# Gathers of the PEER layer's peer_u rows: index read in place, gathers written out without a loop

## Chip, cores and metric

One core of one Trainium2 chip runs the whole program. The time is the device time of one execution in microseconds (us); the kernel before took 2363.63 us (median of 3 runs, 2360.97 to 2365.47).

## What is computed

One residual layer over 256 tokens of width 2048, all in float32: a token mixer (attention and retention), a cross-attention into 256 memory tokens, and a PEER channel mixer. The change lies in the last of these. For every token, 8 heads each select 16 of 16,384 experts, and an expert is one row of `peer_u` and one of `peer_v` (2048 floats, 8 KB each):

```python
q = (h @ w_q).reshape(b, s_len, PEER_HEADS, 2, PEER_QUERY_DIM // 2)
sc = einsum('bshpd,hpkd->bshpk', q, sub_keys)
# ... top 16 of 128 twice, top 16 of their 256 sums -> e_idx, gate = softmax(...)
act = einsum('tkd,td->tk', peer_u[ii], hh)      # ii: 128 experts of each token
w = gg * gelu(act)
out = einsum('tk,tkd->td', w, peer_v[ii])
```

## The kernel before

The program uses raw queues: each engine has one hand-written list of instructions and waits on semaphores. The tokens stand in two tiles of 128, one token to a partition. Up to about 905 us TensorE computes the mixer and the cross-attention. From then on there are four stretches.

**Routing (905 to 1191 us).** TensorE computes the expert scores. VectorE's `route` (two heads a call, one for each of the first two) turns them into columns of the tile `idx`, of 256 columns of 128 expert numbers: column n belongs to slot n of tile 0 for n under 128, of tile 1 above. Each call raises the semaphore `routed` by the heads done. Between the calls stand `dots` of one group each: eight dot products of L1122, each a single VectorE instruction over a gathered block of 128 rows of `peer_u` (128x2048 floats, 1.05 MB) and the tokens' own rows, with the result in one column of `acts`. Each dot raises `dotted` by one.

**Dots (1191 to 1772 us).** The remaining 24 of the 32 groups of eight dots follow one another on VectorE. Between the dots of groups 17 and later stand the 32 one-hot instructions of tile 0 (L1154), after every third dot, which feed ScalarE and TensorE with the work that spreads tile 0's weights over all experts.

GpSimd supplies these blocks. `gather` (L393) issues one indirect DMA, which fetches 128 rows by 128 indices. There are eight buffers (`urows`, NG = 8), so gather n has to wait until dot n-8 is done (`dotted` at n-7). `u_step` (from L399) waits for that, waits for the routing, waits for its own last copy (`idxu_staged`), copies the index column n+1 from `idx` to one of the 16 columns of `idx_u` (L410), and then issues gather n with the column that the step before had staged. The first 32 steps are written out; the other 224 are a loop of 14 rounds with 16 steps each, whose column number is a register value.

**Spreading (1772 to 1858 us).** VectorE, ScalarE and TensorE spread tile 1's weights; VectorE makes the one-hot tiles (L1154).

**Output (1858 to 2361 us).** GpSimd gathers the left halves of 256 blocks of `peer_v` rows (0.52 MB each, six buffers, written out without a loop, the index column read in place from the tile `half_idx`, which lies in `rope`), and VectorE adds each, weighted, to the result (L1206). The first six of these gathers are issued as soon as the last gather of `peer_u` is. Meanwhile SyncE loads all of the right half of `peer_v` in 128 pieces, and TensorE multiplies them with the spread weights (L1521).

Of the kernel before, what the change touches and what calls it, by code (L numbers as in the profile page):

```python
# [10 lines left out]
P = 128  # L11
TT = SEQ // P
# [5 lines left out]
TOPK = 16  # L18
# [11 lines left out]
SLOTS = PH * TOPK  # L30
NG = 8
GROUPS = SLOTS // NG
AHEAD = 4
# [31 lines left out]
def build(nc, x, mem, ln_mix_g, w_in, b_forget, fox_q_g, fox_k_g, ret_g, w_fox_up, w_ret_up, w_out,  # L65
          ln_mem_g, mem_g, w_mq, w_mkv, mem_q_g, mem_k_g, w_mo, ln_ffn_g, w_pq, sub_keys, peer_u, peer_v,
          t_ident, t_tri, t_mask, t_rope, t_decay, t_delta, t_iota, out):
    f32, u32 = mybir.dt.float32, mybir.dt.uint32
    ALU, ACT, AX = mybir.AluOpType, mybir.ActivationFunctionType, mybir.AxisListType
    ds = bass.ds  # L70

    with ExitStack() as ctx:
        def sb(name, shape, dt=f32):
            return ctx.enter_context(nc.sbuf_tensor(name, shape, dt))

        def sem(name):
            return ctx.enter_context(nc.semaphore(name))
# [37 lines left out]
        bst = sb("bn", [P, 4, 6])  # L115
        mv = sb("mean_var", [P, 4, 2])

        idx = sb("expert_idx", [P, TT * SLOTS + NG], u32)
        half_idx = rope[:, :, :, :].rearrange("p a t d -> p (a t d)").bitcast(u32)
        gate = sb("expert_gate", [P, TT * PH, TOPK])  # L120
        lx, le = (gate[:, TT * i:TT * i + TT, 0:8] for i in range(2))
        ibu = sb("idx_u", [P, 2 * NG], u32)
        acts = tri
        keys = vs[:, :, :, :].rearrange("p a b c -> p (a b c)")
        key_bits = keys[:, 256:512].bitcast(u32)
# [33 lines left out]
        urows = [late[:, 8192 + D * k:8192 + D * (k + 1)] for k in range(NG)]  # L159
# [70 lines left out]
        pq_done, pq_stored, scores_done, scores_read = (sem(n) for n in  # L230
            ("pq_done", "pq_stored", "scores_done", "scores_read"))
        sfin_ready, gexp, gate_ready, routed = (sem(n) for n in ("sfin_ready", "gexp", "gate_ready", "routed"))
        idxu_staged = sem("idxu_staged")
        scores1_stored = sem("scores1_stored")
        u_ready = [sem(f"u_ready{s}") for s in range(8)]
        vg_ready = [sem(f"vg_ready{k}") for k in range(NVG)]
# [140 lines left out]
        @block.gpsimd  # L377
        def _(pool):
            pool.wait_ge(fox_stored, 4)
            for h in range(RETH):  # L380
                if h >= 2:
                    pool.wait_ge(rdecayed, h - 1)
                pool.dma_start(pT[:, h % 2, :], t_decay[h]).then_inc(decay_in[h % 2], 16)  # L383
                if h == 1:
                    for t in range(TT):
                        pool.dma_start(memx[:, t, :], mem[0, t * P:(t + 1) * P, :]).then_inc(mem_in, 16)
            pool.wait_ge(rows_T, KT)
            pool.dma_start(keys_raw[:, :, :], sub_keys[0].rearrange("h q k d -> k (h q) d")).then_inc(keys_in, 16)
            pool.wait_ge(keys_T, 4)
            pool.dma_start(ffn_gain, ln_ffn_g[0:1, :].to_broadcast([P, D])).then_inc(ffg_in, 16)  # L390

            def gather(dst, table, index, done):
                pool.indirect_dma_start(out=dst, out_offset=None, in_=table,  # L393
                                        in_offset=bass.IndirectOffsetOnAxis(ap=index, axis=0)).then_inc(done, 16)


            def column(n):
                return idx[:, n:n + 1] if isinstance(n, int) else idx[:, ds(n, 1)]

            def u_step(n, j, i=None):  # L400

                if not isinstance(n, int) or n >= NG:
                    pool.wait_ge(dotted, n - (NG - 1))
                if not isinstance(n, int):

                    pool.wait_ge(routed, i + (2 if j == 15 else 1))
                elif j == 15:
                    pool.wait_ge(routed, n // 16 + 2)
                pool.wait_ge(idxu_staged, n + 1)
                pool.tensor_copy(ibu[:, (j + 1) % 16:(j + 1) % 16 + 1], column(n + 1)).then_inc(idxu_staged, 1)  # L410
                gather(urows[j % NG], peer_u[0], ibu[:, j:j + 1], u_ready[j % NG])

            pool.wait_ge(routed, 1)
            pool.memset(idx[:, TT * SLOTS:], 0)
            pool.tensor_copy(ibu[:, 0:1], idx[:, 0:1]).then_inc(idxu_staged, 1)
            for n in range(AHEAD * NG):
                u_step(n, n % 16)
            with pool.Fori(AHEAD * NG // 16, TT * SLOTS // 16) as i:
                for j in range(16):
                    u_step(16 * i + j, j, i)  # L420

            v_halves = peer_v[0].rearrange("e (h d) -> (e h) d", h=2)
            pool.wait_ge(half_ready, TT)
            for n in range(TT * SLOTS):
                if n >= NVG:
                    pool.wait_ge(vgathered, n - NVG + 1)
                c = n % TT * SLOTS + n // TT
                gather(vgath[n % NVG], v_halves, half_idx[:, c:c + 1], vg_ready[n % NVG])
# [341 lines left out]
        def _(dve):  # L770
# [331 lines left out]
            def shift_gates(t):  # L1102

                g, m = gate[:, t * PH:(t + 1) * PH, :], gsum[:, t * PH:(t + 1) * PH]
                st.link(V.tensor_copy(m, g[:, :, 0]))
                V.tensor_tensor(g, g, m.unsqueeze(2).to_broadcast([P, PH, TOPK]), ALU.subtract).then_inc(sfin_ready, 1)
# [72 lines left out]
            for j in range(4):  # L1179
                dots(AHEAD + j, 0)  # L1180
                dve.wait_ge(scores1_stored, 2 * j + 2)
                route(1, 2 * j, [scores1[:, 2 * j + q // 2, (q % 2) * NKEY:(q % 2 + 1) * NKEY] for q in range(4)])
            dve.sem_inc(routed, 1)
            shift_gates(1)
            divide_gates(1)
            dve.wait_ge(gate_ready, 2)
# [384 lines left out]
```

## Time and profile before

| | us |
|---|---|
| median of 3 runs | 2363.63 |
| the profiled execution's own time | 2363.04 |
| its span, first to last instruction | 2361.2 |
| VectorE busy, whole span | 1612.2 |
| GpSimd busy, whole span | 981.6 |
| gathers of peer_u on GpSimd (L393, 256) | 411.5 |
| index copies on GpSimd (L410, 256) | 304.8 |
| dots on VectorE (L1122, 256) | 581.8 |

PE is TensorE, PEld its weight loads, DVE VectorE, ACT ScalarE, POOL GpSimd, SP SyncE. L393 is line 393 of the kernel. In a row of a group, "out<-in xcount | busy us, mean ns | idle before" says what one instruction writes and reads, how often it ran, its busy time, and how long its engine had stood idle ahead of it, with the releaser. GpSimd's busy time includes the time in which a started instruction stands still. The last columns of a row of stretches are the granted TensorE clock, the mean busy share of the 16 DMA engines and what they moved in GB/s.

### The profile page before, as it was taken

The numbers are of one execution on the slowest core, as the hardware profiler recorded it, in microseconds if no ns is written. First come the engines' busy times: TensorE is split into PE (matmuls) and PEld (weight loads), VectorE is DVE, ScalarE is ACT, GpSimd is POOL, SyncE is SP. The second block draws the span as 40 slices with busy tenths as digits, with TensorE's granted clock in tenths as the row PEclk, the third lists the DMA queues.
The fourth block names the chain that finished last, engine by engine and source line by source line (L and its number), as shares of the span: only waits on it lengthen the run. The fifth ranks groups of instructions, "written<-read, shape, count | busy, mean of one in ns | idle before, by whom it ended". The sixth has DMA issues, their size and how long they took to land.

```text
span 2361.2 us, 17866 instructions
## 1 busy us (share of the span) xinstructions
PE 1529.0 (65%) x5970; PEld 1105.4 (47%) x5970; DVE 1612.2 (68%) x2021; ACT 574.6 (24%) x950; POOL 981.6 (42%) x786
## 2 busy tenths in 40 slices
PE   6999999999999879900000002222106899999990
PEld 5888778888888768800000002221005544444440
DVE  5564445555665555999987788888786666666668
ACT  5443455555544440000000002222106200000000
POOL 0000000000000004576679999999990244454446
PEclk9999999999999999955555555555556799999995
DMA  7554445555655536868679898899992499999999
GB/s 231 191 187 169 138 148 210 180 190 196 223 187 182 175 125 249 339 242 321 229 267 358 340 358 328 330 327 336 332 371 73 170 410 410 409 409 409 409 398 338
DMA packets 185651, 643.00 MB, mean 272 GB/s; under 512 B 23138, under 2 KB 23778, under 8 KB 151906
## 3 DMA queue, kind: packets, MB, share of 16 engines
q0 software_dynamic: 74944, 408.45, 45.4%
q1 hardware_dynamic: 108418, 233.42, 28.0%
q8 instruction: 47, 0.77, 0.1%
q10 hardware_dynamic: 2208, 0.07, 0.1%
q14 instruction: 34, 0.28, 0.0%
HBM read 639.80 MB, written 2.10 MB: 272 GB/s over the span
## 4 chain that ended last, share of the span: by engine, by line
PE 39%; DMA 17%; POOL 17%; DVE 14%; issue 11%; ACT 1%; POOLq 1%; DVEq 0%; ACTq 0%
PE ps L1247 31%; DMA late<-in_peer_v,rope 16%; POOL idx_u L410 11%; POOL late L393 6%; DVE late L1122 5%; PE ps L1461 2%; DVE resid L1206 2%; PE ps L1502 1%; ACT stage L744 1%; DMA gains<-in_ln_mix_g 1%; DVE stage L1154 1%; DVE late L1162 1%; DMA late<-in_peer_u,idx_u 1%; PE ps L1280 1%; PE ps L1269 1%
## 5 line engine op out<-in xcount | busy, mean ns | idle before, releaser
L1247 PE MATMUL ps<-weight_parts,rowsT_parts 128*128 128x512 f32 x3264 | 756.8, 392 | 1.4 <-DVE rowsT_parts L1034 1.4
L1247 PEld LDWEIGHTS ps<-weight_parts,rowsT_parts 128*128 128x128 f32 x3264 | 612.7, 189 | 129.5 <-issue 1.8
L1122 DVE CUSTOM_DVE_ANT_0 late<-late,normed 128x2048 f32<-128x2048 f32 x256 | 581.8, 2296 | 110.8 <-DMA late<-in_peer_u,idx_u 107.5
L782 DVE TENSOR_TENSOR weight_parts<-weight_ring,weight_parts 128x1024 fp32r<-128x1024 f32 x272 | 331.3, 1225 | 337.6 <-ACT weight_parts L444 336.8
L1521 PE MATMUL ps<-normed,late 128*128 128x512 f32 x1024 | 441.6, 594 | 1.1 <-issue 1.1
L1206 DVE SCALAR_TENSOR_TENSOR resid<-late,tri,resid 128x1024 f32<-128x1024 f32 x256 | 328.0, 1285 | 167.5 <-DMA late<-in_peer_v,rope 167.0
L393 POOL DMA_INDIRECT late<-in_peer_u,idx_u x256 | 411.5, 1607 | 40.3 <-POOL idx_u L410 38.3
L393 POOL DMA_INDIRECT late<-in_peer_v,rope x256 | 257.7, 1007 | 326.5 <-DVE resid L1206 309.1
L444 ACT ACTIVATE weight_parts<-weight_ring 128x1024 fp32r<-128x1024 f32 x272 | 287.0, 1061 | 374.0 <-PE ps L1247 371.2
L410 POOL COPY idx_u<-expert_idx 128x1 uint32 (+1 forms) x256 | 304.8, 1190 | 94.8 <-DVE tri L1122 93.8
L1521 PEld LDWEIGHTS ps<-normed,late 128*128 128x128 f32 x1024 | 195.5, 191 | 246.7 <-issue 246.7
L1483 PE MATMUL ps<-ident,head_v 128*128 128x128 f32 x4 | 1.3, 426 | 376.0 <-DVE head_v L1135 376.0
L383 POOL DMA_DIRECT2D att<-in_t_decay x8 | 4.5, 569 | 433.8 <-ACT resid L599 382.5
L1483 PEld LDWEIGHTS ps<-ident,head_v 128*128 128x128 f32 x4 | 0.7, 218 | 376.2 <-issue 376.2
L1502 PE MATMUL ps<-stage 128*128 128x128 f32 x256 | 61.6, 416 | 117.8 <-ACT stage L744 117.8
L1502 PE MATMUL ps<-att 128*128 128x128 f32 x256 | 64.5, 431 | 113.2 <-ACT att L744 113.2
L1502 PEld LDWEIGHTS ps<-stage 128*128 128x128 f32 x256 | 53.0, 307 | 126.8 <-ACT stage L744 126.8
L1502 PEld LDWEIGHTS ps<-att 128*128 128x128 f32 x256 | 55.2, 319 | 121.1 <-ACT att L744 121.1
L390 POOL DMA_DIRECT2D big<-in_ln_ffn_g x1 | 0.5, 546 | 244.6 <-PE ps L1392 244.6
L1461 PE MATMUL ps<-big,weight_ring 128*128 128x256 f32 x416 | 90.8, 379 | 0.0
L1461 PEld LDWEIGHTS ps<-big,weight_ring 128*128 128x128 f32 x416 | 78.9, 190 | 10.4
L1488 PE MATMUL ps<-ident,tri 128*128 128x128 f32 x2 | 0.9, 475 | 121.4 <-DVE tri L1146 121.4
(213 smaller groups left out, 995.4 us busy)
## 6 DMA issues: line engine op xcount, KB each, us to landing
weight_ring<-in_w_in SPq DMA_DIRECT2D x88, 1024.0 KB, 4.9
normed<-in_peer_v SPq DMA_DIRECT2D x128, 512.0 KB, 6.8
weight_ring<-in_w_out SPq DMA_DIRECT2D x16, 1024.0 KB, 5.1
weight_ring<-in_w_peer_q SPq DMA_DIRECT2D x13, 1024.0 KB, 5.6
weight_ring<-in_w_mkv SPq DMA_DIRECT2D x8, 1024.0 KB, 5.0
weight_ring<-in_w_fox_up SPq DMA_DIRECT2D x8, 1024.0 KB, 5.0
weight_ring<-in_w_ret_up SPq DMA_DIRECT2D x8, 1024.0 KB, 5.0
weight_ring<-in_w_mq SPq DMA_DIRECT2D x4, 1024.0 KB, 5.2
```

The source lines that it names most:

```text
L393: pool.indirect_dma_start(out=dst, out_offset=None, in_=table, in_offset=bass.IndirectOffsetOnAxis(ap=index, axis=0)).then_inc(done, 16)
L410: pool.tensor_copy(ibu[:, (j + 1) % 16:(j + 1) % 16 + 1], column(n + 1)).then_inc(idxu_staged, 1)
L444: nc.scalar.activation(ws[:, 0, n % NRING], raw[:, n // 2 % NRING, n % 2 * KU:(n % 2 + 1) * KU], ACT.Copy).then_inc(hi_ready, 1)
L744: nc.scalar.activation(hot[q % NHOT][:, 0, k, :], hot[q % NHOT][:, 0, k, :], ACT.Copy, scale=wT_of[t][:, n:n + 1]).then_inc(hot_scaled, 1)
L782: V.tensor_tensor(ws[:, 1, n % NRING], raw[:, n // 2 % NRING, n % 2 * KU:(n % 2 + 1) * KU], ws_hi[:, n % NRING], ALU.subtract).then_inc(lo ...
L1122: V.tensor_tensor_reduce(out=urows[k], in0=urows[k], in1=hh[:, tile, :], scale=1.0, scalar=0.0, op0=ALU.mult, op1=ALU.add, accum_out=acts[ ...
L1154: V.tensor_tensor(hot[q % NHOT], keysT_of[t][:, :, g * GT:(g + 1) * GT].unsqueeze(3).to_broadcast([P, 2, GT, P]), iota[:, :].unsqueeze(1). ...
L1206: V.scalar_tensor_tensor(xa[:, t, 0:HALF], vgath[n % NVG], acts[:, c:c + 1], xa[:, t, 0:HALF], ALU.mult, ALU.add).then_inc(vgathered, 1)
L1247: ins = T.matmul(ps[:, 2 * par + t, :], hTs[:, rp, k0 + KU * i + kk, t * P:(t + 1) * P], ws[:, wp, n % NRING, kk, :], start=i == 0 and kk ...
L1461: ins = T.matmul(ps[:, 2 * (cc % 2) + n // 2, (n % 2) * SEQ:(n % 2 + 1) * SEQ], weights[:, k, n * P:(n + 1) * P], hT[:, KPC * j + k, :], s ...
L1502: ins = T.matmul(ps[:, 4 + q % 4, k * P:(k + 1) * P], hot[q % NHOT][:, 1, k, :], hot[q % NHOT][:, 0, k, :], start=True, stop=True)
L1521: ins = T.matmul(ps[:, 2 * t + b, :], wide[t][:, i // 64, i % 64, :], vdense[i % NVD][:, b * CW:(b + 1) * CW], start=i == 0, stop=i == NKE ...
```

## The change

The staging tile `idx_u`, its semaphore `idxu_staged`, the copies and the loop are gone, and so are the eight spare columns of `idx` and the memset of them. All 256 gathers are written out. Each waits for `dotted` as before; the first of each sixteen also waits for `routed`; and each reads its index column straight from `idx`. VectorE's extra increment of `routed`, which the look-ahead of the old loop needed, is gone too. Nothing changes in the number of gathers, in their sizes, in their buffers, or in any other engine's work.

```diff
-        idx = sb("expert_idx", [P, TT * SLOTS + NG], u32)
+        idx = sb("expert_idx", [P, TT * SLOTS], u32)
...
-        ibu = sb("idx_u", [P, 2 * NG], u32)
...
-        idxu_staged = sem("idxu_staged")
...
-            def column(n):
-                return idx[:, n:n + 1] if isinstance(n, int) else idx[:, ds(n, 1)]
-
-            def u_step(n, j, i=None):
-
-                if not isinstance(n, int) or n >= NG:
+            for n in range(TT * SLOTS):
+                if n >= NG:
                     pool.wait_ge(dotted, n - (NG - 1))
-                if not isinstance(n, int):
-
-                    pool.wait_ge(routed, i + (2 if j == 15 else 1))
-                elif j == 15:
-                    pool.wait_ge(routed, n // 16 + 2)
-                pool.wait_ge(idxu_staged, n + 1)
-                pool.tensor_copy(ibu[:, (j + 1) % 16:(j + 1) % 16 + 1], column(n + 1)).then_inc(idxu_staged, 1)
-                gather(urows[j % NG], peer_u[0], ibu[:, j:j + 1], u_ready[j % NG])
-
-            pool.wait_ge(routed, 1)
-            pool.memset(idx[:, TT * SLOTS:], 0)
-            pool.tensor_copy(ibu[:, 0:1], idx[:, 0:1]).then_inc(idxu_staged, 1)
-            for n in range(AHEAD * NG):
-                u_step(n, n % 16)
-            with pool.Fori(AHEAD * NG // 16, TT * SLOTS // 16) as i:
-                for j in range(16):
-                    u_step(16 * i + j, j, i)
+                if n % TOPK == 0:
+                    pool.wait_ge(routed, n // TOPK + 1)
+                gather(urows[n % NG], peer_u[0], idx[:, n:n + 1], u_ready[n % NG])
...
-            dve.sem_inc(routed, 1)
```

## Rows read from the trace of the kernel before

**Rows 1.** The chain that ended last, 1191 to 1772 us, by line
```profile
by line: POOL idx_u L410 41.5%; issue 36.6%; POOL late L393 16.6%; DVE late L1122 1.5%; DMA late<-in_peer_u,idx_u 1.3%; POOLq L410 1.2%; POOLq L409 0.9%; POOLq L418 0.2%; POOLq L406 0.2%; DVE expert_gate L1113 0.1%; DVE tri L1122 0.0%; POOL
```

**Rows 2.** Busy time of each engine in the four stretches from 905 us on
```profile
core 0: us, PE busy (x) PEld busy (x) DVE busy (x) ACT busy (x) POOL busy (x), PEclk, DMA share, GB/s
905.00:1191.00 286.00, 96.96 (x476) 85.73 (x474) 264.58 (x645) 9.99 (x26) 176.43 (x146) 0.68 0.77 295
1191.00:1772.00 581.00, 68.03 (x261) 57.83 (x261) 476.91 (x427) 72.64 (x163) 547.38 (x372) 0.50 0.90 334
1772.00:1858.00 86.00, 58.94 (x257) 51.22 (x257) 51.59 (x51) 53.23 (x146) 3.46 (x3) 0.62 0.14 47
1858.00:2361.00 503.00, 441.64 (x1024) 195.53 (x1024) 331.09 (x261) 0.00 (x0) 246.88 (x250) 0.94 1.00 394
```

**Rows 3.** VectorE's waits for rows of peer_u: from 905, then from 1191 us
```profile
DVE late L1122 <- DMA late<-in_peer_u,idx_u: 6.0, 5, 2.1
...
DVE late L1122 <- DMA late<-in_peer_u,idx_u: 101.6, 116, 2.4
```

**Rows 4.** Groups on GpSimd, whole span: loop copies, gathers of peer_v
```profile
L410 POOL COPY idx_u<-expert_idx 128x1 uint32 x224 | 281.2, 1256 | 63.2 <-DVE tri L1122 62.4
...
L393 POOL DMA_INDIRECT late<-in_peer_v,rope x256 | 257.7, 1007 | 326.5 <-DVE resid L1206 309.1 <-issue 17.4
```

**Rows 5.** Timeline, 928 to 936 us: start, duration, engine
```profile
928.80 2.29 DVE L1122 CUSTOM_DVE_ANT_0 late<-late,normed 128x2048 f32<-128x2048 f32 x1
928.94 2.18 POOL L410 COPY idx_u<-expert_idx 128x1 uint32<-128x1 uint32 x1 [6.01 <-DVE tri L1122]
...
931.01 2.29 DVE L1122 CUSTOM_DVE_ANT_0 late<-late,normed 128x2048 f32<-128x2048 f32 x1
931.28 2.85 POOL L393 DMA_INDIRECT late<-in_peer_u,idx_u  x1 [0.16 <-POOL idx_u L410]
...
933.22 2.29 DVE L1122 CUSTOM_DVE_ANT_0 late<-late,normed 128x2048 f32<-128x2048 f32 x1
934.13 1.41 POOL L410 COPY idx_u<-expert_idx 128x1 uint32<-128x1 uint32 x1
```

**Rows 6.** Instructions on the staging tile, 1191 to 1772 us (min/median/max ns)
```profile
L410 POOL COPY idx_u<-expert_idx x184: 192/1414/2352, 1193.6 to 1760.8; 128x1 uint32 x184
L393 POOL DMA_INDIRECT late<-in_peer_u,idx_u x184: 953/962/3077, 1195.8 to 1762.4; - x184
...
DMA to landing us min/median/max: 5.3/8.1/10.6
```

**Rows 7.** Timeline, 1764 to 1773 us: gathers of peer_v beside the last dots
```profile
1764.93 2.29 DVE L1122 CUSTOM_DVE_ANT_0 late<-late,normed 128x2048 f32<-128x2048 f32 x1
1765.89 2.14 POOL L393 DMA_INDIRECT late<-in_peer_v,rope  x1 [0.30 <-issue]
...
1767.41 2.29 DVE L1122 CUSTOM_DVE_ANT_0 late<-late,normed 128x2048 f32<-128x2048 f32 x1 [0.18 <-DMA late<-in_peer_u,idx_u]
1768.33 2.18 POOL L393 DMA_INDIRECT late<-in_peer_v,rope  x1 [0.30 <-issue]
...
1770.82 2.20 POOL L393 DMA_INDIRECT late<-in_peer_v,rope  x1 [0.31 <-issue]
```

**Rows 8.** Busy time in three stretches with a full DMA queue
```profile
1108.00:1123.00 15.00, 0.00 (x0) 0.00 (x0) 14.26 (x58) 0.00 (x0) 4.51 (x7) 0.50 0.96 375
...
1234.00:1246.00 12.00, 0.00 (x0) 0.00 (x0) 10.23 (x9) 0.00 (x0) 11.34 (x10) 0.50 1.01 422
...
1866.00:2300.00 434.00, 434.00 (x1012) 192.36 (x1011) 273.51 (x215) 0.00 (x0) 204.78 (x213) 1.00 1.02 408
```

**Rows 9.** GpSimd's waits, 1858 to 2361 us: total, times, longest
```profile
POOL late L393 <- issue: 15.5, 48, 1.2
```

**Rows 10.** DMA queues of the page: packets, MB, share of 16 engines
```profile
q8 instruction: 47, 0.77, 0.1%
...
q14 instruction: 34, 0.28, 0.0%
```

## The prediction

> **What bounds the kernel now.** I read the chain of waits first. For the stretch of the dots it runs through GpSimd: 41.5% of it is the index copy of L410, 16.6% the gather of L393, and 36.6% "issue", time between GpSimd's instructions for which no releaser is shown; VectorE's dots have 1.5% [rows 1]. Then the busy time by stretch: from 1191 to 1772 us GpSimd is busy 547 of 581 us, VectorE 477, and the DMA engines have a share of 0.90 at 334 GB/s [rows 2]. VectorE waits 101.6 us in this stretch for gathered rows, and 6.0 us in the one before [rows 3]. These 107.6 us are all that a faster supply can give; the reader should keep that cap in mind against the 304.8 us of copies in the table.
>
> Why is GpSimd slow at it? Not for work of its own. A copy takes 192 ns at least and 1414 at the median; a gather takes 953 ns at least and up to 3077 [rows 6]. The timeline shows what stretches them. Dots on VectorE run back to back, 2.21 us from start to start. A copy that starts at 928.94, just after a dot, ends at 931.12, 0.11 us after that dot's end. The gather then starts at 931.28, inside the next dot, and ends at 934.13, 0.91 us after the dot's end at 933.22. The next copy starts inside a dot and again ends with it [rows 5]. So both kinds stand still until the running VectorE instruction ends; a gather needs its 0.9 us after that, but is not held for all of them, as it goes on beside the following dot. With a copy and a gather to each step, a step takes two dots, 4.42 us, while VectorE consumes one block in 2.21. It catches up only where VectorE stands idle: over the whole stretch a gather comes every (1762.4 - 1195.8) / 183 = 3.10 us [rows 6], and VectorE's pace is GpSimd's.
>
> **The change part by part.** The sum is made against the profiled execution, 2363.0 us (span 2361.2 and 1.8 around it), which is 0.6 under the median of the runs.
>
> *The copies.* 256 go, with their semaphore waits. What the pace becomes without them can be seen in the trace, where GpSimd has just gone over to the gathers of peer_v, which read their column in place and wait for no buffer: with dots still running they start at 1765.89, 1768.33 and 1770.82, one to each dot, 2.44 and 2.49 us apart, with dots 2.48 us apart [rows 7]. Over the whole span such a gather takes 1007 ns in the mean, waits included [rows 4], and 0.30 us lie ahead of each [rows 7]: 1.3 us where VectorE is not in its way. So GpSimd now keeps up with VectorE at any pace, and the gathers of peer_u are no longer late because of it. Their mean duration may well rise above the present one: more of them will stand behind a dot. That costs nothing.
>
> *What is late next.* Two things could be, and each gives an end of the range. VectorE itself: 101.6 + 6.0 = 107.6 us less, 2255.4 us. The other is the DMA engines. In this stretch 184 gathers are issued [rows 6], of 128 x 8 KB = 1.0486 MB, together 192.9 MB. The first can no more start at once than now: its dot ends at about 1193.6, the next dot holds it to 1195.8, and 0.9 us later, at 1196.7, it is issued. The shortest time to landing is 5.3 us [rows 6]; less 0.96 for the issue and 2.6 for the transfer, a tail of 1.7 us is left. After the last landing comes one dot of 2.3 us. So this stretch ends at 1196.7 + transfer + 4.0, against 1772.2 now.
>
> The rate with a full queue is read in three places: 375 GB/s at share 0.96 (1108 to 1123 us, when eight gathers had been issued in a burst; the stretch includes the burst's end), 422 at 1.01 (1234 to 1246), and 408 at 1.02 over 434 us of the output stretch, with blocks of 4 KB rows and another queue beside [rows 8]. Eight buffers are enough to keep the queue full: one is in use by the dot, up to 3.1 us (2.21 + 0.9) pass until its next gather is issued, which is about one more, and the other six are 15 us of transfers, against a landing time of 5.3. The long reading of 408 is the best supported, but here nothing else fills the queue when a gather comes late. I take 400, which is nearest to it: 192.9 MB / 400 = 482 us. The stretch ends at 1196.7 + 482.4 + 4.0 = 1683.1, which is 89.1 us sooner. By 408 it would be 98.6 us sooner, by 375 57.0 us.
>
> *The routing stretch.* There VectorE alternates between dots and routing, and all eight gathers of a group land during the routing. The 6.0 us of waiting come where two groups of dots follow one another without a route between them; with one gather to each dot the eight blocks are in time, so I take all 6.0. The bounds are 0 and 6.0 of gain. Against this, gathers that start some us earlier could push loads of w_peer_q in the same stretch, where TensorE and DMA are both loaded; two gathers ahead of one load are 2 x 2.6 = 5.2 us, once or twice, and TensorE has loads in reserve. I take 0, bound 0 to 5 us of loss.
>
> *Loop, memset, waits, the wait for* routed. The first gather starts some 0.6 us sooner, when VectorE has a route to do first: 0. The waits are satisfied long before, as routing is two groups ahead of the dots from the start. The code on GpSimd grows by 208 written-out gathers; bounds 0 and the price in the last rival, taken as 0 because the 256 gathers of peer_v are written out too and show at most 1.2 us of "issue" in front of one [rows 9].
>
> *Spreading and output.* Neither is touched. The output is bound by DMA (share 1.00 [rows 2]) and starts when the spreading ends; both move forward whole. 0.
>
> Sum: 2363.0 - 89.1 - 6.0 = 2267.9. I predict 2268 us.
>
> The rule that speaks most against this gain is in the Trainium skill, "SBUF — State Buffer", section "A bandwidth-pool intuition that's wrong (but worth ruling out)": the memory side gives a core about 358 GB/s and binds before the DMA engines do. By that the kernel would take 2324 us, the far end of the first rival. This case's trace does not agree: 408 GB/s over 434 us [rows 8]. The same page, section "SBUF: two separate sides", says that VectorE and GpSimd lock their shared port pair for a whole instruction and that the other fully blocks, whichever of them came second. Of GpSimd's waiting the trace agrees [rows 5]; what it would mean for VectorE is the last but one of the rivals.
>
> **Rivals.**
> *The DMA engines are slower than I take them.* For it: at share 0.90 they moved 334 GB/s, which in proportion is 371 at a share of 1.00; the burst at 1108 shows 375. Against it: 422 at 1234 with the same gathers. With 371 the transfer takes 520 us, 51.5 + 6.0 less: 2305.5 us. I count 2285 to 2325 to this case; a fixed ceiling at about 358, which is 539 us of transfer and 2324, is its far end and has 0.03 of its chance, as three stretches run above it [rows 8].
> *The DMA engines bind already*, and GpSimd only looks like the bound. For it: share 0.90. Against it: 422 GB/s where GpSimd happened to issue in time, and GpSimd at 547 of 581 us. No change, 2363.
> *Something between*: the gain is there but most of it is lost, in late issues that leave the queue empty: 2325 to 2358.
> *Slower: a gather in place takes two ends of a dot*, one to read the column and one to go on, as copy and gather do now. It would be decided once a step takes over 3.10 us; at 4.42 it is 184 x 1.32 = 243 us more, 2606 us. Against it: one peer_v gather to a dot [rows 7].
> *Slower: a gather that starts in a gap holds the next dot back* until it ends. It would cost up to 0.9 us for each of 184, 166 us, against 95 gained: 2434 us, and decides from 0.5 us each. Against it: the gather from 1765.89 to 1768.03 is still running when a dot starts at 1767.41, and this takes its usual 2.29 us [rows 7].
> *Slower: the written-out code is fetched late* through the same DMA engines, full now. The instruction queues moved 0.77 + 0.28 MB for 17,866 instructions, 59 bytes each, in packets of 16 KB [rows 10]. With three instructions to a gather 208 of them are 37 KB, about three packets. It decides if each holds GpSimd over 32 us; at 40 it is 120 - 95 = 25 us slower, 2388. Against it: the output stretch, with as full a queue and written-out gathers, loses 1.2 us at most in one place [rows 9].
>
> **How the numbers follow.** Forecast, 2253 to 2285: 0.70. Slower DMA: 0.20. Between: 0.03. DMA binds already: 0.03. Two ends of a dot: 0.01. Dots held back: 0.01. Late code: 0.02. The range is 2252 to 2312: from just under VectorE's floor to beyond the 371 GB/s of the first rival; this leaves out some 0.15. A change of 0.2%, about 5 us, is what a measurement can tell. Faster by more: 0.70 + 0.20 + 0.03 = 0.93. Within: 0.03. Slower: 0.04.
>
> **What would show it.** No row of L410; peer_u gathers on GpSimd one to each dot while dots run back to back. VectorE's wait for peer_u rows in the dots stretch down from 101.6 to about 12 us, its length to about 492 us, DMA share near 1.0 at about 400 GB/s. No wait in the group after the first gates. Spreading and output still 86 and 503 us. Wrong if gathers stay over 3 us apart, if the DMA share is 1.0 at under 375 GB/s, if dots take over 2.35 us, or if TensorE stands waiting for w_peer_q before 1000 us.

## The result and the profile after

The changed kernel took 2251.66 us (median of 4 runs, 2245.76 to 2257.80), the kernel before 2362.30 beside it: a ratio of 0.9531, 95% interval 0.9500 to 0.9562. Run again later on another chip it took 2248.25 (2244.99 to 2250.73), ratio 0.9511 (0.9487 to 0.9534). The forecast was 2268 with a range of 2252 to 2312: right in direction and in what bound the kernel before, but the kernel is 16 us faster than forecast. It lies outside the lower end by 0.34 us, which is far less than its own runs lie apart, and the profiled execution, with 2254.68 us, lies inside; so on which side of that end the median falls is luck. That the gain is larger than forecast is not: the two stretches that the change touches are 111.6 us shorter in the profiles below, where 95.1 was forecast and 107.6 was held to be the most.

The same four stretches after the change, against [rows 2] (the columns are those of [rows 2]; the borders have moved with the work):

```profile
905.00:1189.00 284.00, 101.45 (x500) 89.68 (x498) 266.75 (x661) 10.13 (x26) 128.76 (x72) 0.69 0.76 299
1189.00:1665.00 476.00, 67.98 (x261) 57.79 (x261) 467.27 (x427) 72.41 (x163) 409.99 (x190) 0.50 1.00 409
1665.00:1750.00 85.00, 58.24 (x257) 50.15 (x257) 52.53 (x52) 53.30 (x146) 0.00 (x0) 0.64 0.11 42
1750.00:2252.90 502.90, 442.03 (x1024) 195.44 (x1024) 330.35 (x261) 0.00 (x0) 246.29 (x250) 0.94 1.00 394
```

The second row is the change: 476 us in place of 581, VectorE busy 467 of them, the DMA engines at a share of 1.00 and 409 GB/s in place of 0.90 and 334. The last two have not changed.

VectorE's waits for rows of `peer_u`, whole span, and the two gather groups on GpSimd, against [rows 3] and [rows 4]:

```profile
DVE late L1102 <- DMA late<-in_peer_u,expert_idx: 8.3, 41, 0.9
```

```profile
L391 POOL DMA_INDIRECT late<-in_peer_u,expert_idx x256 | 525.5, 2053 | 322.2 <-DVE tri L1102 130.4 <-DVEq L1080 115.9 <-issue 75.9
L391 POOL DMA_INDIRECT late<-in_peer_v,rope x256 | 259.5, 1014 | 331.7 <-DVE resid L1185 313.7 <-issue 18.0
```

The waits fell from 107.6 to 8.3 us. The gathers' mean rose from 1607 to 2053 ns, and costs nothing: most of this is standing behind a dot. The timeline at the start of the dots, which answers [rows 5], shows it:

```profile
1188.93 2.29 DVE L1102 CUSTOM_DVE_ANT_0 late<-late,normed 128x2048 f32<-128x2048 f32 x1
1191.15 2.29 DVE L1102 CUSTOM_DVE_ANT_0 late<-late,normed 128x2048 f32<-128x2048 f32 x1
1191.50 2.75 POOL L391 DMA_INDIRECT late<-in_peer_u,expert_idx  x1 [17.92 <-DVE tri L1102]
1193.36 2.28 DVE L1102 CUSTOM_DVE_ANT_0 late<-late,normed 128x2048 f32<-128x2048 f32 x1
1194.55 1.91 POOL L391 DMA_INDIRECT late<-in_peer_u,expert_idx  x1 [0.30 <-issue]
1195.58 2.28 DVE L1102 CUSTOM_DVE_ANT_0 late<-late,normed 128x2048 f32<-128x2048 f32 x1
1196.76 1.91 POOL L391 DMA_INDIRECT late<-in_peer_u,expert_idx  x1 [0.30 <-issue]
```

Gathers end at 1194.25, 1196.46 and 1198.67, each 0.81 or 0.82 us after a dot's end, 2.21 us apart: one to each dot, where copy and gather together took two.

Set out by four landmarks of each trace (first dot, first dot of group 8, end of the last dot, end of the span), in us:

| | before | after | difference |
|---|---|---|---|
| up to the first dot | 926.6 | 931.1 | +4.5 |
| routing, to the first dot of group 8 | 264.5 | 257.9 | -6.6 |
| stretch of the dots | 581.1 | 476.1 | -105.0 |
| from the last dot to the end | 589.0 | 587.9 | -1.1 |
| span | 2361.2 | 2252.9 | -108.3 |

The 4.5 us ahead of the first dot are no doing of the change, since nothing of it runs there. The two profiles differ there in the granted clock:

```profile
200.00:300.00 100.00, 98.88 (x444) 80.88 (x442) 44.99 (x56) 44.57 (x63) 0.00 (x0) 0.91 0.42 146
```

```profile
200.00:300.00 100.00, 98.87 (x429) 80.83 (x428) 44.59 (x55) 41.78 (x58) 0.00 (x0) 0.88 0.41 141
```

The first is of before, the second of after: 0.91 and 0.88 between 200 and 300 us. So the change itself is worth 112.8 us in this pair of profiles.

### The profile page after: what moved, and what is told of

It reads as the page before. It is cut to its first block, busy times and chain, and to the rows that moved or that the text cites. A ratio compares the mean times of both kernels' runs of the same rounds, so it can differ in the third digit from the quotient of the medians.

```text
span 2252.9 us, 16799 instructions
## 1 busy us (share of the span) xinstructions
PE 1533.7 (68%) x5970; PEld 1108.6 (49%) x5970; DVE 1602.2 (71%) x2021; ACT 574.7 (26%) x950; POOL 792.5 (35%) x528
## 4 chain that ended last, share of the span: by engine, by line
PE 41%; DMA 19%; POOL 18%; DVE 16%; issue 4%; ACT 1%; DVEq 0%; ACTq 0%; POOLq 0%
PE ps L1226 33%; POOL late L391 18%; DMA late<-in_peer_v,rope 17%; DVE late L1102 6%; PE ps L1440 3%; DVE resid L1185 2%; DMA late<-in_peer_u,expert_idx 1%; PE ps L1481 1%; ACT stage L724 1%; DMA gains<-in_ln_mix_g 1%; PE ps L1248 1%; DVE stage L1134 1%; DVE late L1142 1%; PE ps L1259 1%; PE ps L1275 0%
## 5 line engine op out<-in xcount | busy, mean ns | idle before, releaser
L391 POOL DMA_INDIRECT late<-in_peer_u,expert_idx x256 | 525.5, 2053 | 322.2 <-DVE tri L1102 130.4
L1102 DVE CUSTOM_DVE_ANT_0 late<-late,normed 128x2048 f32<-128x2048 f32 x256 | 572.7, 2285 | 9.6 <-DMA late<-in_peer_u,expert_idx 8.3
L724 ACT ACTIVATE stage<-stage,mask 128x128 f32<-128x128 f32 x128 | 40.9, 390 | 105.5 <-DVE stage L1134 105.5
```

Source lines behind the costliest of these rows:

```text
L724: nc.scalar.activation(hot[q % NHOT][:, 0, k, :], hot[q % NHOT][:, 0, k, :], ACT.Copy, scale=wT_of[t][:, n:n + 1]).then_inc(hot_scaled, 1)
L1102: V.tensor_tensor_reduce(out=urows[k], in0=urows[k], in1=hh[:, tile, :], scale=1.0, scalar=0.0, op0=ALU.mult, op1=ALU.add, accum_out=acts[ ...
```

## The experiments

**Where the runs lie apart.** The changed kernel once more, without an edit.

> The changed kernel as it is, to see how far its own runs lie apart and where. If the 112 us come from the stretch of the dots alone, every run is 105 to 115 us under the kernel before. Theory of a clock dip: runs that differ by more than 3 us differ in the stretch up to 905 us (where the granted clock of the first changed profile was 0.88 between 200 and 300 us and the stretch ended 4.5 us late), and not in the dots (476 us from the first dot of group 8 to the end of the last). Rival: the full DMA queue makes the dots themselves vary; then that stretch moves by as much as the whole.

Measured: 2248.25 us; the profiled execution 2246.68, span 2244.9. This profiled execution is 8.0 us shorter than the first, of which the part up to the first dot has 7.5 (923.6 against 931.1); the stretch of the dots is 475.9 against 476.1. Its clock between 200 and 300 us:

```profile
200.00:300.00 100.00, 98.87 (x456) 81.36 (x455) 46.46 (x57) 45.71 (x64) 0.00 (x0) 0.95 0.46 152
```

Over all twelve profiles of this study the granted clock there and the start of the first dot go together: 0.88 and 931.1 (twice), 0.90 and 928.5 (twice) or 929.5, 0.91 and 926.6, 0.95 and 923.5 to 923.8 (three), 0.97 and 921.6 to 922.1 (three). The size fits too: 0.97 for 0.88 over 100 us is 9 us of work at full clock, and the starts differ by up to 9.5. The theory of a clock dip holds, and the rival falls. All that follows is therefore compared by stretches, which this does not touch.

The other part of the expectation missed: every run was to be 105 to 115 us under the kernel before, and the median is 118.4 us under the 2366.66 measured beside it. The kernel before was not profiled on that chip. The next two kernels were; they have a copy to each gather and take the old time, and their stretch of the dots is 586 us, 5 more than in the profile of before. The rest is not accounted for.

**Loop or copies?** Only the loop goes:

```diff
-            for n in range(AHEAD * NG):
+            for n in range(TT * SLOTS):
                 u_step(n, n % 16)
-            with pool.Fori(AHEAD * NG // 16, TT * SLOTS // 16) as i:
-                for j in range(16):
-                    u_step(16 * i + j, j, i)
```

> Only the loop goes, the 256 copies stay, each one step ahead of its gather as before. Theory of the two ends (a copy and a gather each stand still until a running VectorE instruction ends): nothing is gained, 2357 to 2363 us, gathers still 3.1 us apart in the stretch of the dots, VectorE waits about 100 us for rows of peer_u there. Rival, the loop's register work is the cost: 2250 to 2270 us. Both at work: between 2280 and 2340.

Measured: 2367.4 us, ratio 1.0008 (0.9984 to 1.0032). The copies and gathers in the stretch of the dots:

```profile
L410 POOL COPY idx_u<-expert_idx x184: 192/1412/2354, 1194.9 to 1769.4; 128x1 uint32<-128x1 uint32 x184
L393 POOL DMA_INDIRECT late<-in_peer_u,idx_u x184: 953/962/3083, 1197.3 to 1771.0; - x184
```

The minima and medians are those of the loop to 2 ns [rows 6], and the gathers are 3.14 us apart. The loop cost nothing that can be measured; the stretch of the dots took 586.3 us without it. Nor was the 36.6% of "issue" in the chain [rows 1] register work: without the loop "issue" has 4.3% of the same stretch of the chain and the gather 52.0%, where it had 16.6%, at the same pace. The gain belongs to the copies.

**A copy that nobody waits for.** Into the changed kernel, ahead of each gather (`scratch` is a tile of eight columns, `side` a semaphore):

```diff
...
+                if n >= NG:
+                    pool.wait_ge(side, n - (NG - 1))
+                pool.tensor_copy(scratch[:, n % NG:n % NG + 1], idx[:, n:n + 1]).then_inc(side, 1)
                 gather(urows[n % NG], peer_u[0], idx[:, n:n + 1], u_ready[n % NG])
```

> The changed kernel with one copy of an index column put in front of each gather, whose result nothing reads and for which the gather does not wait (the copy writes one of eight scratch columns). Theory of the two ends: the copy alone is enough to bring the old pace back, 2345 to 2365 us, about 100 us of VectorE waits. Rival, the old cost was the wait of the gather on its staged column (semaphore and look-ahead): 2252 to 2270 us.

Measured: 2365.55 us, ratio 1.0008 (0.9984 to 1.0032); stretch of the dots 586.6 us, routing 265.5. The bare copy brings all of the old time back, so it was not the gather's wait on its staged column:

```profile
L404 POOL COPY scratch<-expert_idx x184: 192/1412/2351, 1189.5 to 1761.7; 128x1 uint32<-128x1 uint32 x184
```

**A memset in its place.** The same kernel with this line in place of the copy:

```diff
+                pool.memset(scratch[:, n % NG:n % NG + 1], 0).then_inc(side, 1)
```

> As the kernel with one unused copy ahead of each gather, but a memset of that scratch column, which writes SBUF and reads nothing. If every GpSimd instruction on SBUF stands still beside a dot, 2345 to 2365 us. If only those that read SBUF do, which is what the Trainium skill, SBUF - State Buffer, section SBUF: two separate sides, states for VectorE instructions with two SBUF inputs, then each memset takes 0.1 to 0.2 us, gathers still come one to a dot, and the time is 2250 to 2262 us.

Measured: 2254.56 us, ratio 0.9531 (0.9503 to 0.9560); stretch of the dots 476.3 us. The memsets in the stretch of the dots, and the timeline beside a dot and a one-hot instruction (L1139):

```profile
L404 POOL MEMSET scratch<- x184: 99/118/169, 1188.7 to 1643.5; 128x1 uint32 x184
```

```profile
1400.64 2.29 DVE L1107 CUSTOM_DVE_ANT_0 late<-late,normed 128x2048 f32<-128x2048 f32 x1
1401.51 0.12 POOL L404 MEMSET scratch<- 128x1 uint32 x1
1401.83 1.91 POOL L393 DMA_INDIRECT late<-in_peer_u,expert_idx  x1 [0.19 <-issue]
1402.86 0.08 DVE L1107 DVE_READ_ACCUMULATOR2_ANT tri<- 128x1 f32 x1
1402.86 1.22 DVE L1139 TENSOR_TENSOR att<-head_q,iota 128x1024 f32<-128x1024 f32 x1
1403.73 0.12 POOL L404 MEMSET scratch<- 128x1 uint32 x1
```

The memset at 1401.51 starts 0.87 us into a dot and is done in 0.12 us; the gather behind it is held until the dot's end at 1402.93 and ends 0.81 us later. None of the 184 memsets took over 0.17 us. So of the two small instructions the one that reads SBUF stands still and the one that only writes it does not. That it is the read of the index column for which a gather stands still would fit, but was not tried by itself. In the Trainium skill, "SBUF — State Buffer", section "SBUF: two separate sides", this is the rule that a VectorE instruction with two SBUF inputs takes the shared pair only against a GpSimd instruction that reads SBUF. These two kernels agree with it: 110 us for the copy, at most 0.4 us in the stretch for the memset.

Nor does every VectorE instruction hold a copy. In the routing stretch of the kernel before, a copy starts beside an instruction of `route` and is done before it:

```profile
1107.77 0.20 POOL L410 COPY idx_u<-expert_idx 128x1 uint32 x1
1107.77 0.28 DVE L1059 MATCH_REPLACE8 att<-att,big 128x128 f32<-128x128 f32 x1
```

The dots and the one-hots, which do hold copies, both read two tiles in SBUF; no run here varies that alone.

**VectorE's floor.** Gathers of half the bytes; the dots keep their length but multiply the tokens' rows with themselves, so the weights of the experts are not the reference's:

```diff
-                gather(urows[n % NG], peer_u[0], idx[:, n:n + 1], u_ready[n % NG])
+                gather(urows[n % NG][:, 0:HALF], peer_u[0].rearrange("e (h d) -> (e h) d", h=2), idx[:, n:n + 1], u_ready[n % NG])
...
-                    V.tensor_tensor_reduce(out=urows[k], in0=urows[k], in1=hh[:, tile, :], scale=1.0,
+                    V.tensor_tensor_reduce(out=urows[k], in0=hh[:, tile, :], in1=hh[:, tile, :], scale=1.0,
```

> The changed kernel with gathers of half the bytes (128 x 4 KB, the left halves of other rows), and dots of the old length that multiply the tokens' rows with themselves, so the expert weights are not the reference's. This takes the DMA engines off the bound and leaves VectorE's floor. Theory that both are close: the stretch of the dots goes from 476 to 464 us (192 x 2.21 + 32 x 1.14 + 3), no waits for rows; 2232 to 2242 us. Rival, VectorE's floor is 107.6 us under the kernel before, as I had it: no more than the changed kernel, 2248 to 2255.

Measured: 2240.5 us; stretch of the dots 464.1 us, as forecast, and routing 258.0. Its dots there:

```profile
L1102 DVE CUSTOM_DVE_ANT_0 late<-normed 128x2048 f32<-128x2048 f32 x192 | 427.9, 2295 | 0.1
```

VectorE idles 0.1 us ahead of 192 dots. The floor of the two stretches is thus 117.0 + 6.5 = 123.5 us under the kernel before, not 107.6 (581.1 - 464.1 and 264.5 - 258.0).

**The DMA engines' ceiling.** Full gathers, dots over 1024 of 2048 columns, so the weights again are not the reference's:

```diff
-                    V.tensor_tensor_reduce(out=urows[k], in0=urows[k], in1=hh[:, tile, :], scale=1.0,
+                    V.tensor_tensor_reduce(out=urows[k][:, 0:HALF], in0=urows[k][:, 0:HALF], in1=hh[:, tile, 0:HALF], scale=1.0,
```

> The changed kernel with full gathers but dots over the left half of each row (1024 of 2048 columns), so the weights are not the reference's. This takes VectorE off the bound and leaves the DMA engines' ceiling for these gathers. Theory: 422 GB/s throughout, the stretch from the first dot of group 8 to the last dot's end 457 to 465 us. Rival, my figure of 400 GB/s: 482 to 490 us. Rival, 375: 515. In both the routing stretch is some 68 us shorter (64 dots x 1.07), so the whole kernel is 2165 to 2175 us, or 2190 to 2200, or 2220 and more.

Measured: 2195.3 us; stretch of the dots 468.7 us, routing 213.3. In the stretch:

```profile
1140.00:1600.00 460.00, 68.00 (x261) 57.80 (x261) 268.93 (x418) 71.10 (x162) 204.81 (x190) 0.50 1.01 420
```

420 GB/s for 460 us with nothing but these gathers; 400 and 375 fall. The stretch is 3.7 us over the 457 to 465 that I had expected of it: 468.7 is 192.9 MB / 420 = 459 and 9 us of start and end. The whole kernel is 20 us over its forecast and lies, by its time alone, where I had put the rival of 400 GB/s. That is a coincidence, since I had let the routing stretch shrink by all that its dots lost: it gave 44.6 of 68 us. VectorE there waits 9.9 us for rows, where the changed kernel has none, and 20.1 us for TensorE's scores, where it was 7.3 in the second profile of the changed kernel: together 22.7 of the 23.4 us missing.

**How deep the queue must be.** The changed kernel with four, then six blocks in circulation, in place of eight:

```diff
-                if n >= NG:
-                    pool.wait_ge(dotted, n - (NG - 1))
+                if n >= 4:
+                    pool.wait_ge(dotted, n - 3)
```

> The changed kernel, but gather n waits for dot n-4 and not n-8: four blocks in circulation. Four dots then hold a whole round: up to 3.1 us until the gather is issued, 4.4 to landing, 2.3 for the dot, 9.8 us unloaded for four dots, 10 to 12 with transfers beside it. Stretch of the dots 500 to 560 us, kernel 2275 to 2330 us. Rival, the port and not the depth rules: unchanged, 2248 to 2255.

Measured: 2356.5 us, ratio 0.9977 (0.9955 to 0.9999); stretch of the dots 545.5 us, as forecast, and 360 to 364 GB/s from 1400 to 1700 us. The kernel is slower than the 2275 to 2330 forecast, since routing suffers too, 283.8 us against 257.9, which I had left out; these stretches are of the fastest of its ten runs, 14 us under the median. Half the buffers give back nearly all of the gain.

> As with four blocks, but six: 9.8 us unloaded for six dots is 1.6 us a dot, under both floors. Theory, eight buffers are more than the queue needs: unchanged, 2246 to 2256 us. Rival, the remaining 8 us of waits come from too shallow a queue: 2258 us or more.

Measured: 2265.69 us, ratio 0.9581 (0.9544 to 0.9618); stretch of the dots 485.3 us, 9.2 more. Here the rival holds. VectorE's waits there:

```profile
DVE late L1102 <- DMA late<-in_peer_u,expert_idx: 14.1, 76, 0.2
```

No wait is over 0.2 us, but there are 76 in place of 41. Each costs more than it shows: the waits grew by 6 us and the stretch by 9.

**Staging that is cheap.** The changed kernel with the staging tile back, and one copy of 16 columns for 16 gathers:

```diff
...
                 if n % TOPK == 0:
                     pool.wait_ge(routed, n // TOPK + 1)
+                    if n >= 2 * TOPK:
+                        pool.wait_ge(dotted, n - NG)
+                    h = n // TOPK % 2 * TOPK
+                    pool.tensor_copy(ibu[:, h:h + TOPK], idx[:, n:n + TOPK]).then_inc(idxu_staged, 1)
+                    pool.wait_ge(idxu_staged, n // TOPK + 1)
...
-                gather(urows[n % NG], peer_u[0], idx[:, n:n + 1], u_ready[n % NG])
+                gather(urows[n % NG], peer_u[0], ibu[:, n % 32:n % 32 + 1], u_ready[n % NG])
```

> The changed kernel with the staging kept, but one copy of 16 index columns for 16 gathers (16 copies in all, each waited for at once, columns in two halves of 16). Theory of the two ends: a copy costs one dot's end wherever it stands, so 11 or 12 of them in the stretch of the dots hold GpSimd some 2.2 us each, which eight buffers take up: stretch 476 to 480 us, kernel 2248 to 2258. Rival, what costs is that a gather reads a staged column: 2355 to 2365.

Measured: 2260.78 us, ratio 0.9572 (0.9539 to 0.9606); stretch of the dots 486.4 us. The rival falls: a gather may well read a staged column. But the expectation was 6 us too good: 11 copies, 1.46 us each at the median, cost 10 us, and are not wholly taken up by the buffers, as the kernel with six blocks also says of a queue a little less deep.

**Both floors by turns.** Tile 0's one-hot instructions spread thinner:

```diff
-            def dots(g, tile, hot_group=NWG):
+            def dots(g, tile, hot_group=NWG, hot_at=()):
...
-                    if k % 3 == 1 and hot_group + k // 3 < NWG:
-                        make_hot(0, hot_group + k // 3)
+                    if k in hot_at and hot_group + hot_at.index(k) < NWG:
+                        make_hot(0, hot_group + hot_at.index(k))
...
-                dots(g, 1, 3 * (g - GROUPS - 1))
+                q = g - GROUPS - 1
+                dots(g, 1, 2 * q + max(q - 7, 0), (1, 5) if q < 7 else (1, 4, 7))
```

> The changed kernel with tile 0's 32 one-hot instructions spread thinner over the dots: two to a group in groups 17 to 23, three in 24 to 29, in place of three in 17 to 27. VectorE then needs 2.21 + 2 x 1.14 / 8 = 2.50 us a dot instead of 2.64 in the first part, which is the DMA engines' 2.49 at 422 GB/s. Theory that both floors bind by turns: waits go from 8 to 3 to 6 us, stretch of the dots 476 to 470 to 474 us, the whole 2 to 5 us less. Rival: the waits fall between 1250 and 1335 us, ahead of the one-hots, and nothing moves (476).

Measured: 2250.92 us, ratio 0.9516 (0.9490 to 0.9542), the time of the changed kernel; stretch of the dots 474.3 us, some 2 less. The rival is nearer. Of the changed kernel's 8.3 us of waits 6.7 lie ahead of the one-hots, where the edit cannot reach them, and only the last 1.6 us went. The whole time could not have shown the 2 us: in this profile the output stretch took 509 us, 6 more than in the two of the changed kernel, for a reason that is open. In the changed kernel the stretch divides into parts where the DMA engines bind and one where VectorE does:

```profile
1245.00:1335.00 90.00, 0.00 (x0) 0.00 (x0) 84.25 (x75) 0.00 (x0) 78.09 (x38) 0.50 1.01 422
1500.00:1560.00 60.00, 18.54 (x72) 15.88 (x72) 60.00 (x55) 18.65 (x41) 52.99 (x24) 0.50 1.00 399
```

and with the one-hots spread thinner, in the second of them:

```profile
1500.00:1560.00 60.00, 16.84 (x66) 14.25 (x64) 60.00 (x55) 17.86 (x40) 52.33 (x23) 0.50 1.01 422
```

In the first VectorE is busy 84 of 90 us and the engines move 422 GB/s; in the second VectorE is busy 60 of 60, and 399 GB/s is about its own pace, one block of 1.0486 MB in (8 x 2.21 + 3 x 1.14) / 8 = 2.64 us. Spread thinner, the one-hots leave the engines their 422. With 476 us against floors of 464 and 469, no further gain of size lies in this stretch without less work for both.

## Why the prediction was right or wrong

*GpSimd bounds the dots, by its copies.* Right, and the runs show it: the loop alone changes nothing, and one unused copy to a gather brings the whole 110 us back. "No change" and "something between" fall with this. My ends of dots at [rows 5] were the starts of the next ones; by the rows' own durations the dots end at 931.09 and 933.30, so a copy ends 0.03 and a gather 0.83 us behind them. Nothing in the sum hangs on it.

*A gather in place takes one dot's end, not two, and does not hold dots back.* Right: gathers 2.21 us apart, and no dot of over 2.30 us in the whole profile of the changed kernel. The two slower rivals on this fall.

*The rate of the DMA engines: 400 GB/s.* This step failed in size. Of the three readings [rows 8] I took one below the longest, with the argument that nothing else fills the queue. The kernel with short dots moved 420 over 460 us, and the changed kernel 422 from 1245 to 1400 us. The reading at 1234 us had it; the one at 1108 had both edges of a burst (377 in its first 4 us, 423 from 1116 to 1119, 295 in its last 2), and the 408 of the output stretch had other blocks. I forecast the stretch to end 492.0 us after its first dot; it took 476.1. At 420 my own sum would have been 23.0 us lower (459.4 for 482.4), 469, which is what the kernel with short dots took. The remaining 7 us were not taken apart by a run: VectorE holds the rate to 399 beside the one-hots, but with these spread thinner only some 2 us came back. My sum let one limit bind throughout; here two of nearly the same size bind by turns.

*VectorE's floor, 107.6 us, as the cap.* This step failed too, and it is what put the result outside the range: the two stretches gained 111.6 us, where the cap (2255.4 us) allowed 107.6. The sum of the waits is not all that they cost. Back to back, dots start 2.21 us apart, as each overlaps the one before. One that waits for data has lost this. From the trace of before:

```profile
1290.47 2.32 DVE L1122 CUSTOM_DVE_ANT_0 late<-late,normed 128x2048 f32<-128x2048 f32 x1 [0.19 <-DMA late<-in_peer_u,idx_u]
...
1293.04 2.29 DVE L1122 CUSTOM_DVE_ANT_0 late<-late,normed 128x2048 f32<-128x2048 f32 x1 [0.24 <-DMA late<-in_peer_u,idx_u]
```

The starts are 2.57 us apart. The row shows an idle time of 0.24; against 2.21 the loss is 0.36. Over the 116 waits of the stretch the floor kernel gives (117.0 - 101.6) / 116 = 0.13 us each; in the changed kernel it gives (12.0 - 8.3) / 41 = 0.09, with six blocks (21.2 - 14.1) / 76 = 0.09, and with four (81.4 - 66.9) / 124 = 0.12. The range's lower end stood on this cap, and the granted clock between 200 and 300 us, worth up to some 5 us either way between runs, was not in it at all.

*Routing, 6.0 us.* Right: 6.6, and no wait for rows is left there. TensorE did not stand waiting for `w_peer_q`.

*Eight buffers are enough.* Right of eight; the reasoning behind it was too generous. I counted 15 us of transfers against a landing time of 5.3, by which six should have done as well; they cost 9 us, and four cost 69 in this stretch.

*Code growth, memset, waits: 0; spreading and output unchanged.* Right within 1.1 us. The instruction queues moved what they did before, 0.77 and 0.28 MB.

*DMA ceiling rivals.* They fall: 422 GB/s against 371 from the share. The 358 GB/s to a core of the Trainium skill, "SBUF — State Buffer", section "A bandwidth-pool intuition that's wrong (but worth ruling out)", do not fit this case either, where one core moved 420 over 460 us. A busy share of 0.90 at 334 GB/s did not mean that 371 was the end: share and rate do not go in proportion. With four blocks the engines show it at almost full share:

```profile
1400.00:1500.00 100.00, 23.50 (x90) 19.97 (x91) 92.05 (x87) 25.39 (x60) 75.88 (x35) 0.50 0.96 361
```

Why the share is so high at the lower rate stays open. Also open is why the granted clock between 200 and 300 us differs from run to run.

## What to carry to other kernels

On this chip a small copy on GpSimd, and an indirect DMA, stood still until the running VectorE instruction (here with two SBUF inputs) ended; so count such steps on GpSimd per VectorE instruction, not its busy time, and put a gather's index where it can be read in place, or stage many columns in one copy. When a starved engine's waits are to go, price each wait at its idle time plus what back-to-back instructions overlap (0.09 to 0.13 us here), and take the DMA rate from a stretch with the same transfers and a full queue.

## What was not expected of the hardware

A memset on GpSimd passed beside a dot in 0.12 us, where a copy of the same size took 1.41 at the median. And 16 DMA engines moved 420 to 422 GB/s from gathers of 8 KB rows alone, more than the 408 with 4 KB rows and a second queue.
